# Seven places for rounded weights instead of five, two raw slots fewer, and parts of a LayerNorm on another engine

## The chip, the cores and the metric

The kernel runs on all 8 cores of one Trainium2 chip. Each core has its own instruction streams for TensorE (PE), VectorE (DVE), ScalarE (ACT), GpSimd (POOL) and SyncE (SP), which issues most of the transfers from HBM. The cores don't talk to each other. The metric is the device time in microseconds of the slowest core; lower is better. Before the change it is 851.86 us (median of three runs, 851.07 to 851.93).

## What is computed

One layer on x of 1 x 1024 x 1024 in float32, each core doing 128 of the tokens in the end (and the tokens before them that these need):

```
x = x + 0.5 * SwiGLU_1(RMSNorm(x))
h = RMSNorm(x);  proj = h @ w_in  ->  conv input | q | k | v | two gates
A = pointwise(silu(LayerNorm(depthwise_conv_31(glu(conv input)))))
B = (dilated sliding-window attention, 3 groups x 4 heads, merged) @ attn_w_out
x = x + (sigmoid(g_A) * A + sigmoid(g_B) * B) @ w_o
x = x + 0.5 * SwiGLU_2(RMSNorm(x));   out = RMSNorm(x)
```

## The kernel before, in words

Every product that involves a weight is made of three matmuls of rounded halves: an operand is split into hi (rounded to fp32r) and lo (the rest), and hi*hi, hi*lo and lo*hi are added in PSUM (`products`). So every weight passes four stations, and the order of all of them is written out by hand, engine by engine:

1. **Load.** From the mixer on, the weights come as 154 slabs of 128 x 1024 float32, two to a load of 1 MB. SP issues the 77 loads (0 to 76) in order, each into a raw slot; load d brings slabs 2d and 2d + 1. A load waits until both slabs that lay in its slot have been split (`slab_split`), and SP waits in order. There are 3 raw slots from the start; more are opened once the memory under them is dead (`EXTRA_FROM`, `EXTRA_SLOTS`), 11 in the end.
2. **Round.** ACT copies a slab into a place of `w_hi` (line 1129), once the load has landed and PE has finished with the slab that had the place. There are 5 places, so slab s waits for slab s - 5.
3. **Split.** DVE subtracts: `w_lo` = raw - `w_hi` (line 1444). This frees the raw slot.
4. **Use.** PE waits for `slab_split` and multiplies.

ACT and DVE have other work too, and both put it between the slabs with the same call: `at_slab(s)` first brings rounding (or splitting) up to slab s + 4, which are 5 slabs from s on, and only then goes on to what stands behind it.

```
def at_slab(s):
    split_until(s + N_W)
```

All engines take their instructions in order, so whatever stands behind an `at_slab` waits for the landing of the last slab that it names.

Slabs 52 to 67 are the weights of the gates, 68 to 71 of the attention output, 72 to 79 of the convolution's pointwise product, 80 to 87 of w_o, 88 to 153 of the second feed-forward part. That last part goes in chunks of 512 hidden columns (the last one 256): up and gate product of chunk n (`hidden_chunk`), silu on ACT (`gate_hidden`), product on DVE (`weigh_hidden`), transposes on PE (`turn_hidden`), rounding and splitting of the result (`round_hidden` on ACT at line 1399, `rest_of_hidden` on DVE at line 1865), then the down product (`down_chunk`). The order on PE at the end is: up 4, down 3 (slabs 140 to 143), up 5 (144 to 147), down 4 (148 to 151), down 5 (152 and 153). Down 4 starts with `f2_ready`, which `rest_of_hidden(4)` gives. Ahead of `round_hidden(4)` and `rest_of_hidden(4)` stands `at_slab(144)`, ahead of `gate_hidden(5)` and `weigh_hidden(5)` stands `at_slab(146)`.

The convolution's LayerNorm lies among the slabs of the gates: mean by matmul, subtraction on DVE (1780), square on ACT (1336), mean of squares by matmul, square root on ACT (1342), reciprocal and scaling on DVE (1785, 1787), then eight Silu on ACT, one for each of 8 tiles with its gain and bias (1350), rounding on ACT (1356) and the rest on DVE (1793).

In the w_o part, PE makes the product in quarters of 256 columns, two slabs each (`WO_ORDER`), transposes the last quarter of its input (`turn_mixed(3)`) inside it, and transposes each quarter of the result (`turn_residual`).

The final gain, 0.5 MB, is loaded by POOL's own queue once the gates are made.

Of the kernel before, what the change touches and what calls it, by code (L numbers as in the profile page):

```python
# [27 lines left out]
P = 128  # L28
# [78 lines left out]
WO_ORDER = ((0, 0), (1, 0), (0, 1), (1, 1), (2, 0), (2, 1), (3, 0), (3, 1))  # L107
# [39 lines left out]
EXTRA_FROM = ((S_V[0][3] + N_W) // 2 + N_RAW, (S_GATES + 6 + N_W) // 2 + N_RAW + 2, (S_CONV + N_W) // 2 + N_RAW + 4,  # L147
              (S_WO + N_W) // 2 + N_RAW + 5)
EXTRA_SLOTS = ((3, 4), (9, 10), (5,), (6, 7, 8))
SLOT, LAST_IN_SLOT, LOAD_NUMBER = [], [], []  # L150
_free = list(range(N_RAW))
for _d in range(N_DMAS):
# [4 lines left out]
    _free.append(_slot)  # L157
# [51 lines left out]
def build_block(nc, first_in, x_in, w_slabs, taps_in, consts, slopes_in, dists, final_gain, out):  # L209
    with ExitStack() as ctx:  # L210
# [36 lines left out]
        with ExitStack() as attention:  # L247
# [7 lines left out]
            late_raw = alloc("late_raw", [P, 2, 2 * SLAB], F32, attention)  # L255
# [6 lines left out]
            y = alloc("y", [P, KT, P], F32, attention)  # L262
        with ExitStack() as second:
# [129 lines left out]
        y_act, n_rounded, n_ready = sem("y_act"), sem("n_rounded"), sem("n_ready")  # L393
# [81 lines left out]
        def _(sp):  # L475
# [30 lines left out]
            for d in range(N_DMAS):  # L506
# [67 lines left out]
        def _(pe):  # L574
# [6 lines left out]
            def weights(s, cols):  # L581
                return ring_slab(w_hi, s)[:, cols], ring_slab(w_lo, s)[:, cols]
# [407 lines left out]
            for n, (j, half) in enumerate(WO_ORDER):  # L990
# [1061 lines left out]
```

## Time and profile before

| | |
|---|---|
| median of three runs | 851.86 us |
| the profiled execution | 852.09 us |
| its span, slowest core (core 2) | 850.3 us |
| spans of all cores | 846.3 to 850.3 us |
| PE busy | 834.8 us, 98% |
| DVE busy | 667.3 us, 78% |
| ACT busy | 396.9 us, 47% |
| transfers | 122.07 MB, mean 144 GB/s |

Everything below is told against the profiled execution, whose time is 1.8 us more than its span. PE is busy nearly everywhere; the average over the whole span hides that the transfers are nearly idle for the first two thirds and saturated in the last 110 us. The windows of the trace show this stage by stage, the waits who held PE up, and the chain of waits what the end hung on. Times inside the trace are microseconds from the start of the span.

### The profile page before, as it was taken

The page shows a single profiled execution, that of the slowest core. Times are in us where ns is not written, and L with a number is a line of the kernel's source. Part 1 is how long each engine was busy: PE and PEld are TensorE (multiplying, and loading weights), DVE is VectorE, ACT ScalarE, POOL GpSimd, SP SyncE. Part 2 cuts the span into 40 slices and gives each one's busy share as a digit, 9 for nine tenths or more (in the row PEclk, how much of TensorE's full clock was granted, in tenths as well). Part 3 has the DMA queues.
Part 4 walks back from the last instruction along what each step waited for, and adds up shares of the span by engine and source line. Part 5 has one row for each costly group of instructions (what it writes and reads, how often), then busy time and mean ns, then how long its engine had stood idle before and what let it go on. Part 6 is the DMA issues. An engine that isn't in the chain of part 4 may idle for free.

```text
span 850.3 us, 12404 instructions; the slowest of 8 cores (846.3 to 850.3 us)
## 1 busy us (share of the span) xinstructions
PE 834.8 (98%) x4936; PEld 785.1 (92%) x4936; DVE 667.3 (78%) x975; ACT 396.9 (47%) x498; POOL 27.3 (3%) x23
## 2 busy tenths in 40 slices
PE   7999999999999999999999999999999999899996
PEld 5999999999999999999999989988997888888885
DVE  4889987757677677774876966967999977989986
ACT  5534343414324324421343244364233679698865
POOL 0000000000000000000000531100000000000000
PEclk9999999999999999999999999999999999999998
DMA  8220331411321332141124125558233496999993
GB/s 245 102 101 1 99 94 56 149 50 50 100 86 63 101 93 56 59 140 50 50 79 170 57 97 179 182 207 252 100 115 132 135 303 215 302 338 333 340 334 126
DMA packets 21225, 122.07 MB, mean 144 GB/s; under 512 B 2480, under 2 KB 2736, under 8 KB 9392
## 3 DMA queue, kind: packets, MB, share of 16 engines
q1 hardware_dynamic: 20160, 118.76, 42.9%
q10 hardware_dynamic: 864, 1.99, 0.7%
q0 software_dynamic: 144, 0.52, 0.4%
q8 instruction: 40, 0.66, 0.3%
q14 instruction: 17, 0.14, 0.1%
HBM read 120.74 MB, written 0.52 MB: 143 GB/s over the span
## 4 chain that ended last, share of the span: by engine, by line
PE 78%; DVE 10%; DMA 6%; ACT 3%; issue 2%; SPq 0%; DVEq 0%; ACTq 0%
PE ps L577 10%; PE ps L579 10%; PE ps L578 10%; PE ps L665 9%; PE ps L668 9%; PE ps L669 9%; PE ps L611 6%; PE ps L609 6%; PE ps L607 6%; DMA last_raw<-w_slabs 4%; DVE w_lo L1444 2%; DMA raw<-w_slabs 2%; DVE w_lo L1435 1%; PE ps L858 1%; ACT w_hi L1129 1%
## 5 line engine op out<-in xcount | busy, mean ns | idle before, releaser
L1115 ACT ACTIVATE w_hi<-raw 128x1024 fp32r<-128x1024 f32 (+2 forms) x112 | 101.1, 908 | 159.1 <-PE ps L665 61.6
L1435 DVE TENSOR_TENSOR w_lo<-raw,w_hi 128x1024 fp32r<-128x1024 f32 (+2 forms) x112 | 115.8, 1039 | 50.1 <-ACT w_hi L1115 49.6
L1129 ACT ACTIVATE w_hi<-raw 128x1024 fp32r<-128x1024 f32 x92 | 96.0, 1056 | 84.3 <-PE ps L577 76.2
L1444 DVE TENSOR_TENSOR w_lo<-raw,w_hi 128x1024 fp32r<-128x1024 f32 x92 | 112.2, 1236 | 26.2 <-ACT w_hi L1129 25.4
L607 PE MATMUL ps<-f_hi,w_hi 128*128 128x352 f32 x352 | 112.0, 320 | 0.3 <-DVE x_and_norms L1645 0.3
L609 PE MATMUL ps<-f_lo,w_hi 128*128 128x352 f32 x352 | 112.0, 321 | 0.0
L668 PE MATMUL ps<-h_lo,w_hi 128*128 128x352 f32 x288 | 92.6, 322 | 0.0
L665 PE MATMUL ps<-h_hi,w_hi 128*128 128x352 f32 x288 | 92.6, 322 | 0.0
L669 PE MATMUL ps<-h_hi,w_lo 128*128 128x352 f32 x288 | 92.5, 321 | 0.0
L611 PE MATMUL ps<-f_hi,w_lo 128*128 128x352 f32 x352 | 84.9, 322 | 0.0
L577 PE MATMUL ps<-h_hi,w_hi 128*128 128x288 f32 (+2 forms) x224 | 71.7, 320 | 0.0
L579 PE MATMUL ps<-h_hi,w_lo 128*128 128x288 f32 (+2 forms) x224 | 71.5, 319 | 0.0
L578 PE MATMUL ps<-h_lo,w_hi 128*128 128x288 f32 (+2 forms) x224 | 71.5, 319 | 0.0
L665 PE MATMUL ps<-t_hi,w_hi 128*128 128x352 f32 x216 | 69.6, 322 | 0.0
L669 PE MATMUL ps<-t_hi,w_lo 128*128 128x352 f32 x216 | 69.3, 321 | 0.0
L668 PE MATMUL ps<-t_lo,w_hi 128*128 128x352 f32 x216 | 69.2, 320 | 0.0
L577 PE MATMUL ps<-w_hi,h_hi 128*128 128x512 f32 (+1 forms) x176 | 68.6, 390 | 0.3 <-DVE w_lo L1444 0.3
L579 PE MATMUL ps<-w_hi,h_lo 128*128 128x512 f32 (+1 forms) x176 | 67.0, 381 | 0.0
L1686 DVE SCALAR_TENSOR_TENSOR y<-z,taps,y 128x128 f32<-128x128 f32 x240 | 67.0, 351 | 0.0
L578 PE MATMUL ps<-w_lo,h_hi 128*128 128x512 f32 (+1 forms) x176 | 66.9, 380 | 0.0
L607 PEld LDWEIGHTS ps<-f_hi,w_hi 128*128 128x128 f32 x352 | 66.1, 188 | 0.6 <-DVE x_and_norms L1645 0.6
L609 PEld LDWEIGHTS ps<-f_lo,w_hi 128*128 128x128 f32 x352 | 66.1, 188 | 0.0
(218 smaller groups left out, 1753.1 us busy)
## 6 DMA issues: line engine op xcount, KB each, us to landing
raw<-w_slabs SPq DMA_DIRECT2D x61, 1024.0 KB, 6.3
raw<-w_slabs SPq DMA_DIRECT2D x18, 768.0 KB, 6.7
late_raw<-w_slabs SPq DMA_DIRECT2D x10, 1024.0 KB, 16.2
key_raw<-w_slabs SPq DMA_DIRECT2D x9, 1024.0 KB, 24.4
last_raw<-w_slabs SPq DMA_DIRECT2D x9, 1024.0 KB, 24.9
raw<-w_slabs SPq DMA_DIRECT2D x20, 256.0 KB, 5.2
later_raw<-w_slabs SPq DMA_DIRECT2D x3, 1024.0 KB, 24.6
x_and_norms<-x_in SPq DMA_DIRECT2D x4, 352.0 KB, 13.1
```

The costliest lines, as they stand in the source:

```text
L577: first = pe.matmul(dst, left[0], right[0], start=start, stop=False)
L578: pe.matmul(dst, left[0], right[1], start=False, stop=False)
L579: return first, pe.matmul(dst, left[1], right[0], start=False, stop=stop)
L607: at = pe.matmul(dst[h], hi, m_hi[:, part[h]], start=start, stop=False)
L609: pe.matmul(dst[h], hi, m_lo[:, part[h]], start=False, stop=False)
L611: end = pe.matmul(dst[h], lo, m_hi[:, part[h]], start=False, stop=stop)
L665: at = pe.matmul(dst, hi, m_hi[:, k], start=start and k == 0, stop=False)
L668: pe.matmul(dst, hi, m_lo[:, k], start=False, stop=False)
L669: end = pe.matmul(dst, lo, m_hi[:, k], start=False, stop=stop and k == 3)
L1129: a.activation(ring_slab(w_hi, s), raw_slab(s), ACT.Copy).then_inc(slab_rounded, 1)
L1435: v.tensor_tensor(ringed(w_lo, first, n, wide), staged(d, at, n, wide), ringed(w_hi, first, n, wide).bitcast(F32), ALU.subtract).then_inc( ...
L1444: v.tensor_tensor(ring_slab(w_lo, s), raw_slab(s), ring_slab(w_hi, s).bitcast(F32), ALU.subtract).then_inc(slab_split, 1)
```

## The change

From slab 52 on (the gates) two more places for rounded weights, `later_hi` and `later_lo`, join the five. Rounding slab s then waits for slab s - 7 and `at_slab(s)` goes up to slab s + 6. The place of a slab comes from a table made in advance (`W_SLOT`, `W_EARLIER`); the first use of a new place waits for the last value product (`v_ready`). The memory comes from the raw slots: the two `late_raw` slots are gone, two `value_raw` slots are used once each, `key_raw` has three slots in place of two, and they are opened at other points: three slots at load 35 (once all scores are made), the two that are used once at load 41 (once all attention outputs are made), one at 47, three at 52. Before, two were opened at load 31, two at 36, one at 45, three at 50. In the end there are 10 raw slots in turn in place of 11.

Three smaller things. The LayerNorm's square goes from ACT to DVE, and the gain and bias go from the eight Silu to eight operations on DVE, so that ACT makes one Silu over all 1024 columns. The order of w_o's slabs is changed, and with it the places of `turn_mixed(3)` and `turn_residual`. `x2` and `g2` lie in memory of `mix_a` and `mix`.

Where nothing else is said, "..." marks what is left out.

```diff
-WO_ORDER = ((0, 0), (1, 0), (0, 1), (1, 1), (2, 0), (2, 1), (3, 0), (3, 1))
+WO_ORDER = ((0, 0), (1, 0), (2, 0), (0, 1), (1, 1), (2, 1), (3, 0), (3, 1))
+RESIDUAL_AFTER = (4, 5, 6)
...
-EXTRA_FROM = ((S_V[0][3] + N_W) // 2 + N_RAW, (S_GATES + 6 + N_W) // 2 + N_RAW + 2, (S_CONV + N_W) // 2 + N_RAW + 4,
-              (S_WO + N_W) // 2 + N_RAW + 5)
-EXTRA_SLOTS = ((3, 4), (9, 10), (5,), (6, 7, 8))
+WIDER_FROM = S_GATES
+N_LATER_W = 2
+W_SLOT, W_EARLIER = [], []
+_free = [(_w, None) for _w in range(N_W)]
+for _s in range(N_SLABS):
+    if _s == WIDER_FROM + N_W:
+        _free = [(N_W + _w, None) for _w in range(N_LATER_W)] + _free
+    _w, _earlier = _free.pop(0)
+    W_SLOT.append(_w)
+    W_EARLIER.append(_earlier)
+    _free.append((_w, _s))
...
+def ahead(s):
+    return N_W + (N_LATER_W if s >= WIDER_FROM else 0)
+
+
+EXTRA_FROM = ((S_GATES + 6 + ahead(S_GATES)) // 2 + N_RAW, (S_GATES + 12 + ahead(S_GATES)) // 2 + N_RAW + 3,
+              (S_CONV + ahead(S_CONV)) // 2 + N_RAW + 5, (S_WO + ahead(S_WO)) // 2 + N_RAW + 6)
+EXTRA_SLOTS = ((3, 4, 5), (6, 7), (8,), (9, 10, 11))
+USED_ONCE = (6, 7)
...
-    _free.append(_slot)
+    if _slot not in USED_ONCE:
+        _free.append(_slot)
...
-            late_raw = alloc("late_raw", [P, 2, 2 * SLAB], F32, attention)
+            later_hi = alloc("later_hi", [P, N_LATER_W, SLAB], F32R, attention)
+            later_lo = alloc("later_lo", [P, N_LATER_W, SLAB], F32R, attention)
...
+            value_raw = alloc("value_raw", [P, 2, 2 * SLAB], F32, values)
...
+            x2 = mix_a
+            g2 = mix[:, :].rearrange("p (a b) -> p a b", a=2)
...
-            key_raw = alloc("key_raw", [P, 2, 2 * SLAB], F32, last)
+            key_raw = alloc("key_raw", [P, 3, 2 * SLAB], F32, last)
...
                     if d == EXTRA_FROM[0]:
 
-                        sp.wait_ge(v_ready, sum(BLOCKS))
+                        sp.wait_ge(scores_ready, SLOTS * GROUPS)
                     if d == EXTRA_FROM[1]:
 
-                        sp.wait_ge(scores_ready, SLOTS * GROUPS)
+                        sp.wait_ge(o_ready, SLOTS)
...
-                    if n == 1 and i == 2:
+                    if n == 2 and i == 0:
...
                     end.then_inc(wo_ready, 1)
-                    if j >= 2:
-                        turn_residual(j - 1)
-                elif j == 2:
-                    turn_residual(0)
+                if n in RESIDUAL_AFTER:
+                    turn_residual(RESIDUAL_AFTER.index(n))
...
-                    if s >= N_W:
-
-                        act.wait_ge(slab_used, s - N_W + 1)
+                    if W_EARLIER[s] is not None:
+
+                        act.wait_ge(slab_used, W_EARLIER[s] + 1)
+                    elif W_SLOT[s] >= N_W:
+
+                        act.wait_ge(v_ready, sum(BLOCKS))
                     else:
                         act.wait_ge(granule_used, G_END + 2 * s + 2 - RING)
-                    a.activation(ring_slab(w_hi, s), raw_slab(s), ACT.Copy).then_inc(slab_rounded, 1)
+                    a.activation(slab_hi(s), raw_slab(s), ACT.Copy).then_inc(slab_rounded, 1)
...
-                split_until(s + N_W)
+                split_until(s + ahead(s))
...
-            act.wait_ge(y_centred, 1)
-            a.activation(y_square[:, :, :], y[:, :, :], ACT.Square).then_inc(y_squared, 1)
...
-            act.wait_ge(y_scaled, 1)
-            for i in range(KT):
-                a.activation(y[:, i, :], y[:, i, :], ACT.Silu, scale=vec[:, V_LNG + i:V_LNG + i + 1],
-                             bias=vec[:, V_LNB + i:V_LNB + i + 1]).then_inc(y_act, 1)
+            act.wait_ge(y_biased, KT)
+            a.activation(y[:, :, :], y[:, :, :], ACT.Silu).then_inc(y_act, 1)
...
-                at_slab(S_WO + WO_LAST[j + 1] if j < 3 else S_UP2[0] + 2)
+                at_slab(S_WO + RESIDUAL_AFTER[j] if j < 3 else S_UP2[0] + 2)
...
-                split_until(s + N_W)
+                split_until(s + ahead(s))
...
+            dve.wait_ge(y_centred, 1)
+            v.tensor_tensor(y_square[:, :, :], y[:, :, :], y[:, :, :], ALU.mult).then_inc(y_squared, 1)
...
+            dve.wait_ge(y_scaled, 1)
+            for i in range(KT):
+                v.tensor_scalar(y[:, i, :], y[:, i, :], vec[:, V_LNG + i:V_LNG + i + 1], vec[:, V_LNB + i:V_LNB + i + 1],
+                                ALU.mult, ALU.add).then_inc(y_biased, 1)
```

`slab_hi(s)` and `slab_lo(s)` give the place of slab s from `W_SLOT`.

How this moves instructions. First **DVE in the LayerNorm**, from the maximum of the last head's scores on; before:

```order
L1739 TENSOR_SCALAR neg_max<-denom 128x1 [waits max_made]
L1444 TENSOR_TENSOR w_lo<-late_raw,w_hi 128x1024 [waits slab_rounded] x2
L1780 TENSOR_TENSOR y<-y,ps 128x1024 [waits y_mean_ready]
L1747 TENSOR_TENSOR a_lo<-ps,a_hi 128x128 [waits a_rounded]
L1743 RECIPROCAL denom<-denom 128x1 [waits exp_made]
L1444 TENSOR_TENSOR w_lo<-late_raw,w_hi 128x1024 [waits slab_rounded] x2
L1785 RECIPROCAL ln_rstd<-ln_rstd 128x128 [waits y_rooted]
L1787 TENSOR_TENSOR y<-y,ln_rstd 128x1024 [waits y_inverted]
L1747 TENSOR_TENSOR a_lo<-ps,a_hi 128x128 [waits a_rounded]
L1444 TENSOR_TENSOR w_lo<-raw,w_hi 128x1024 [waits slab_rounded] x3
L1747 TENSOR_TENSOR a_lo<-ps,a_hi 128x128 [waits a_rounded]
L1444 TENSOR_TENSOR w_lo<-raw,w_hi 128x1024 [waits slab_rounded]
```

and with the change:

```order
L1770 TENSOR_SCALAR neg_max<-denom 128x1 [waits max_made]
L1475 TENSOR_TENSOR later_lo<-raw,later_hi 128x1024 [waits slab_rounded] x2
L1811 TENSOR_TENSOR y<-y,ps 128x1024 [waits y_mean_ready]
L1813 TENSOR_TENSOR y_square<-y 128x1024 [waits y_centred]
L1778 TENSOR_TENSOR a_lo<-ps,a_hi 128x128 [waits a_rounded]
L1774 RECIPROCAL denom<-denom 128x1 [waits exp_made]
L1475 TENSOR_TENSOR w_lo<-raw,w_hi 128x1024 [waits slab_rounded] x2
L1818 RECIPROCAL ln_rstd<-ln_rstd 128x128 [waits y_rooted]
L1820 TENSOR_TENSOR y<-y,ln_rstd 128x1024 [waits y_inverted]
L1823 TENSOR_SCALAR y<-y,x_and_norms 128x128 [waits y_scaled]
L1823 TENSOR_SCALAR y<-y,x_and_norms 128x128 x7
L1778 TENSOR_TENSOR a_lo<-ps,a_hi 128x128 [waits a_rounded]
L1475 TENSOR_TENSOR w_lo<-raw,w_hi 128x1024 [waits slab_rounded] x2
```

The square and the eight affine operations are new, and every slab here is the one two numbers further on. Before, the three splits after the scaling are of slabs 66, 67 and 68; now the two are of 68 and 69.

Second, **ACT at the end**, from the silu of chunk 4 (the `ACTIVATE g2`, now in `mix`) to the last rounding of weights; `slab_loaded` with a number is the landing in that raw slot. Before:

```order
L1393 ACTIVATE g2<-ps,row_rstd 128x512 [waits f2_made,gate2_ready]
L1129 ACTIVATE w_hi<-last_raw 128x1024 [waits slab_used,slab_loaded6] x2
L1129 ACTIVATE w_hi<-last_raw 128x1024 [waits slab_used,slab_loaded7] x2
L1129 ACTIVATE w_hi<-last_raw 128x1024 [waits slab_used,slab_loaded8]
L1399 ACTIVATE f2_hi<-ps 128x512 [waits f2_turned]
L1129 ACTIVATE w_hi<-last_raw 128x1024 [waits slab_used,slab_loaded8]
L1129 ACTIVATE w_hi<-raw 128x1024 [waits slab_used,slab_loaded0]
L1393 ACTIVATE g2<-ps,row_rstd 128x256 [waits f2_made,gate2_ready]
L1129 ACTIVATE w_hi<-raw 128x1024 [waits slab_used,slab_loaded0]
L1129 ACTIVATE w_hi<-key_raw 128x1024 [waits slab_used,slab_loaded9] x2
```

and with the change:

```order
L1424 ACTIVATE mix<-ps,row_rstd 128x512 [waits f2_made,gate2_ready]
L1164 ACTIVATE w_hi<-last_raw 128x1024 [waits slab_used,slab_loaded10] x2
L1164 ACTIVATE later_hi<-last_raw 128x1024 [waits slab_used,slab_loaded11] x2
L1164 ACTIVATE w_hi<-key_raw 128x1024 [waits slab_used,slab_loaded5]
L1430 ACTIVATE f2_hi<-ps 128x512 [waits f2_turned]
L1164 ACTIVATE w_hi<-key_raw 128x1024 [waits slab_used,slab_loaded5]
L1164 ACTIVATE w_hi<-raw 128x1024 [waits slab_used,slab_loaded2]
L1424 ACTIVATE mix<-ps,row_rstd 128x256 [waits f2_made,gate2_ready]
L1164 ACTIVATE w_hi<-raw 128x1024 [waits slab_used,slab_loaded2]
```

Before, the rounding of the hidden chunk 4 (`f2_hi` 128x512) stands behind the first slab of load 74, which is in raw slot 8; now it stands behind the first slab of load 75, in raw slot 5. The last silu stood behind load 75 (slot 0) and now stands behind load 76 (slot 2), the last one. DVE has the same order.

Third, **SP's queue** from load 7 to load 49. Before (the first row ends with load 30):

```order
L527 DMA raw<-w_slabs 128x2048 [waits slab_split] x24
L527 DMA late_raw<-w_slabs 128x2048 [waits v_ready]
L527 DMA late_raw<-w_slabs 128x2048
L527 DMA raw<-w_slabs 128x2048 [waits slab_split] x3
L527 DMA key_raw<-w_slabs 128x2048 [waits scores_ready]
L527 DMA key_raw<-w_slabs 128x2048
L527 DMA late_raw<-w_slabs 128x2048 [waits slab_split] x2
L527 DMA raw<-w_slabs 128x2048 [waits slab_split] x3
L527 DMA key_raw<-w_slabs 128x2048 [waits slab_split] x2
L527 DMA later_raw<-w_slabs 128x2048 [waits n_ready]
L527 DMA late_raw<-w_slabs 128x2048 [waits slab_split] x2
L527 DMA raw<-w_slabs 128x2048 [waits slab_split] x2
```

and with the change (the first row ends with load 34):

```order
L561 DMA raw<-w_slabs 128x2048 [waits slab_split] x28
L561 DMA key_raw<-w_slabs 128x2048 [waits scores_ready]
L561 DMA key_raw<-w_slabs 128x2048 x2
L561 DMA raw<-w_slabs 128x2048 [waits slab_split] x3
L561 DMA value_raw<-w_slabs 128x2048 [waits o_ready]
L561 DMA value_raw<-w_slabs 128x2048
L561 DMA key_raw<-w_slabs 128x2048 [waits slab_split] x3
L561 DMA raw<-w_slabs 128x2048 [waits slab_split]
L561 DMA later_raw<-w_slabs 128x2048 [waits n_ready]
L561 DMA raw<-w_slabs 128x2048 [waits slab_split] x2
L561 DMA key_raw<-w_slabs 128x2048 [waits slab_split] x2
```

Load 41 was a plain one that waited for the split of slab 69; now the load that waits for that split is load 40, and 41 and 42 go into fresh slots.

## Rows read from the trace of the kernel before

**Rows 1.** The page: span, and busy time of PE, DVE and ACT.

```profile
span 850.3 us, 12404 instructions; the slowest of 8 cores (846.3 to 850.3 us)
PE 834.8 (98%) x4936; PEld 785.1 (92%) x4936; DVE 667.3 (78%) x975; ACT 396.9 (47%) x498; POOL 27.3 (3%) x23
```

**Rows 2.** Windows: stretch, its length, busy (instructions) by engine, PE clock, DMA share, GB/s.

```profile
693.00:704.00 11.00, 11.00 (x83) 10.33 (x83) 6.36 (x8) 9.02 (x14) 0.00 (x0) 1.00 1.00 308
704.00:707.00 3.00, 3.00 (x20) 2.58 (x19) 2.71 (x4) 2.52 (x5) 0.00 (x0) 1.00 0.72 240
707.00:710.50 3.50, 3.50 (x27) 3.27 (x26) 1.23 (x1) 3.47 (x7) 0.00 (x0) 1.00 0.43 178
714.00:717.50 3.50, 3.43 (x16) 2.48 (x14) 3.50 (x5) 3.50 (x5) 0.72 (x1) 1.00 0.00 0
...
740.00:760.00 20.00, 19.60 (x121) 16.86 (x120) 17.18 (x27) 16.44 (x26) 0.00 (x0) 1.00 1.00 341
760.00:780.00 20.00, 20.00 (x94) 16.47 (x93) 19.77 (x19) 18.15 (x21) 0.00 (x0) 1.00 0.99 326
...
800.00:820.00 20.00, 20.00 (x91) 16.43 (x91) 16.96 (x16) 14.66 (x17) 0.00 (x0) 1.00 1.00 339
```

**Rows 3.** Waits of PE from 700 us on: who for whom, us, times, longest.

```profile
PE ps L959 <- DVE mix L1818: 1.2, 3, 0.9
PE ps L577 <- DVE m_lo L1806: 1.1, 1, 1.1
PE ps L577 <- DVE w_lo L1444: 0.6, 2, 0.3
PE ps L577 <- DVE f_lo L1865: 0.6, 1, 0.6
```

**Rows 4.** The chain that ended last, 801 to 835 us: start, us, what.

```profile
801.52 30.46 DMA last_raw<-w_slabs
...
832.00 1.07 ACT w_hi L1129
...
833.09 1.23 DVE w_lo L1444
834.32 0.61 DVE f_lo L1865
...
834.97 0.50 PE ps L577
```

**Rows 5.** Timeline of ACT, roundings of weights in the last 50 us, with the waits before them.

```profile
803.54 2.19 ACT L1129 ACTIVATE w_hi<-key_raw 128x1024 fp32r<-128x1024 f32 x2 [0.56 <-DMA key_raw<-w_slabs]
...
834.49 1.06 ACT L1129 ACTIVATE w_hi<-raw 128x1024 fp32r<-128x1024 f32 x1
...
836.92 2.01 ACT L1129 ACTIVATE w_hi<-key_raw 128x1024 fp32r<-128x1024 f32 x2
```

**Rows 6.** Timeline of SP: the issue of load 41.

```profile
715.33 0.33 SPq L527 DMA_DIRECT2D raw<-w_slabs  x1
```

**Rows 7.** Timelines of ACT and DVE around the LayerNorm.

```profile
695.88 1.06 ACT L1336 ACTIVATE y_square<-y 128x1024 f32<-128x1024 f32 x1 [1.94 <-DVE y L1780]
...
708.57 3.19 ACT L1350 ACTIVATE y<-y,x_and_norms 128x128 f32<-128x128 f32 x8
...
688.95 1.79 DVE L1733 SCALAR_TENSOR_TENSOR scores_odd<-dist,slopes,ps 128x384 f32<-128x384 f32 x3
...
703.20 0.95 DVE L1785 RECIPROCAL ln_rstd<-ln_rstd 128x128 f32<-128x128 f32 x1 [0.26 <-ACT ln_rstd L1342]
704.19 1.22 DVE L1787 TENSOR_TENSOR y<-y,ln_rstd 128x1024 f32<-128x1024 f32 x1
...
712.74 1.23 DVE L1444 TENSOR_TENSOR w_lo<-raw,w_hi 128x1024 fp32r<-128x1024 f32 x1 [4.23 <-ACT w_hi L1129]
714.09 1.21 DVE L1444 TENSOR_TENSOR w_lo<-raw,w_hi 128x1024 fp32r<-128x1024 f32 x1
```

**Rows 8.** Timeline of DVE: ten operations of the convolution, 128 x 128.

```profile
663.19 2.70 DVE L1686 SCALAR_TENSOR_TENSOR y<-z,taps,y 128x128 f32<-128x128 f32 x10
```

More of the change, by code:

```diff
@@ L262, in build_block @@
             y = alloc("y", [P, KT, P], F32, attention)
+        with ExitStack() as values:
+            alloc("values_place", [P, KEYS + 2 * D_MODEL + 2 * SLOTS * P + 2 * KT * P + 4 * SLAB + 768], F32, values)
+            value_raw = alloc("value_raw", [P, 2, 2 * SLAB], F32, values)
         with ExitStack() as second:
@@ L310, in build_block @@
             mix_a = alloc("mix_a", [P, D_MODEL], F32, last)
+            x2 = mix_a
             mix = alloc("mix", [P, D_MODEL], F32, last)
+            g2 = mix[:, :].rearrange("p (a b) -> p a b", a=2)
             m_hi = alloc("m_hi", [P, KT, P], F32R, last)
             sq_row = alloc("sq_row", [P, 512], F32, last)
-            alloc("ln_place", [P, 2 * KT * 2 * CONV_EACH // 2 + KEYS + P - 3 * D_MODEL - 512], F32, last)
-            key_raw = alloc("key_raw", [P, 2, 2 * SLAB], F32, last)
+            alloc("ln_place", [P, KT * 2 * CONV_EACH + KEYS + P - 3 * D_MODEL - 512], F32, last)
+            key_raw = alloc("key_raw", [P, 3, 2 * SLAB], F32, last)
             m_lo = alloc("m_lo", [P, KT, P], F32R, last)
-            x2 = alloc("x2", [P, D_MODEL], F32, last)
             h2_hi = alloc("h2_hi", [P, KT, P], F32R, last)
             h2_lo = alloc("h2_lo", [P, KT, P], F32R, last)
-            g2 = alloc("g2", [P, 2, 512], F32, last)
         ps = ctx.enter_context(nc.psum_tensor("ps", [P, 8, 512], F32))
@@ L392, in build_block @@
             sem("y_var_ready"), sem("y_rooted"), sem("y_inverted"), sem("y_scaled"))
-        y_act, n_rounded, n_ready = sem("y_act"), sem("n_rounded"), sem("n_ready")
+        y_biased, y_act, n_rounded, n_ready = sem("y_biased"), sem("y_act"), sem("n_rounded"), sem("n_ready")
         gates_ready, gates_kept, half_made = sem("gates_ready"), sem("gates_kept"), sem("half_made")
@@ L421, in raw_slot, with slab_place, slab_hi, slab_lo @@
                 return flat(raw[:, 4 * n:4 * n + 4, :])
-            if n < N_RAW + 2:
-                return late_raw[:, n - N_RAW, :]
-            if n == N_RAW + 2:
+            if n < N_RAW + 3:
+                return key_raw[:, n - N_RAW, :]
+            if n < N_RAW + 5:
+                return value_raw[:, n - N_RAW - 3, :]
+            if n == N_RAW + 5:
                 return later_raw[:, :]
-            if n >= N_RAW + 6:
-                return key_raw[:, n - N_RAW - 6, :]
-            return last_raw[:, n - N_RAW - 3, :]
+            return last_raw[:, n - N_RAW - 6, :]
         def raw_slab(s):
             return raw_slot(s // 2)[:, s % 2 * SLAB:(s % 2 + 1) * SLAB]
-        def ring_slab(w, s):
-            at = (G_END + 2 * s) % RING
-            return flat(w[:, at:at + 2, :])
+        def slab_place(ring, later, s):
+            n = W_SLOT[s]
+            if n >= N_W:
+                return later[:, n - N_W, :]
+            at = (G_END + 2 * n) % RING
+            return flat(ring[:, at:at + 2, :])
+        def slab_hi(s):
+            return slab_place(w_hi, later_hi, s)
+        def slab_lo(s):
+            return slab_place(w_lo, later_lo, s)
         def staged(d, first, n, wide=GRANULE):
@@ L581, in weights @@
             def weights(s, cols):
-                return ring_slab(w_hi, s)[:, cols], ring_slab(w_lo, s)[:, cols]
+                return slab_hi(s)[:, cols], slab_lo(s)[:, cols]
             def cols(k, width=P):
@@ L1354, in _ @@
             at_slab(S_GATES + 13)
-            act.wait_ge(y_act, KT)
+            act.wait_ge(y_act, 1)
             a.activation(n_hi[:, :, :], y[:, :, :], ACT.Copy).then_inc(n_rounded, 1)
@@ L1443, in split_until @@
                     dve.wait_ge(slab_rounded, s + 1)
-                    v.tensor_tensor(ring_slab(w_lo, s), raw_slab(s), ring_slab(w_hi, s).bitcast(F32),
+                    v.tensor_tensor(slab_lo(s), raw_slab(s), slab_hi(s).bitcast(F32),
                                     ALU.subtract).then_inc(slab_split, 1)
@@ L1839, in _ @@
                 if j >= 1:
-                    at_slab(S_WO + WO_LAST[j] if j < 4 else S_UP2[0] + 2)
+                    at_slab(S_WO + RESIDUAL_AFTER[j - 1] if j < 4 else S_UP2[0] + 2)
                     rest_of_h2(j - 1)
```

## The prediction

> **What bounds the kernel now.** I read the page first, then windows, then PE's waits, the chain that ended last, and timelines. The page [rows 1] says that PE is busy 98% of the span. The reader should see there that little is to be won on PE, and not yet what sets the end. The windows [rows 2] show it: from 740 us on the DMA share is 0.99 or 1.00 at 326 to 341 GB/s, and in 714.0 to 717.5 it is 0.00. The stream of loads starts again at 717.5 and doesn't stop. In a window of 20 us there PE makes 91 to 94 matmuls. A slab takes six, so this is some 15.4 slabs, or one load each 2.6 us. The stream is slower: the first slab of load 65 is rounded at 803.54, right after a wait for its landing, that of load 74 at 832.00 [rows 4, 5], so nine loads took 28.46 us, 3.16 us each. What PE has in advance shrinks by half a microsecond with each load.
>
> The chain [rows 4] ends in this. Load 74 lands 30.46 us after its issue (it queues, that is no latency), ACT rounds from 832.00, DVE splits, then splits the hidden chunk 4, and PE starts down 4 at 834.97, which is **2.97 us behind the landing**. PE waited 0.6 us for that [rows 3]. Its other waits from 700 us on are 1.2, 1.1 and 0.6 us, together 2.9 us. So on this core PE and the stream arrive almost together.
>
> **The change: the end.** `at_slab` now names two slabs more. The hidden chunk 4 is split only when the first slab of load 75, no longer of load 74, is rounded and split. Load 75 had landed by 834.49, since its rounding begins there with no wait shown [rows 5]. At 3.16 us a load it would have been 835.2; I take the row. With the same 2.97 us, down 4 starts at 837.46, **2.5 us later** than 834.97 (ends: 2.0, a guess at how much sooner than its rounding it may have landed, and 3.2). The silu of chunk 5 now stands behind load 76, rounded at 836.92 [rows 5]: rounding 1.06, split 1.23 and product 0.5 end at 839.7. PE wants it two slabs and a start, 2.8 us, into down 4, at 840.3. It costs nothing, with 0.6 us to spare. Behind down 4 nothing changes.
>
> **Does the stream come sooner?** More places for rounded slabs free raw slots sooner, but one raw slot is missing. Eleven slots and five places hold 27 slabs, ten and seven hold 27 too. In the steady state load d waits for the same use by PE as before. So only the start of the unbroken stream counts.
>
> - Before: load 41 waits for the split of slab 69, which ends at 715.30 [rows 7]; it is issued at 715.33 [rows 6] and data flow from 717.5 [rows 2], 2.2 us later. From there 36 loads are to come (41 to 76).
> - With the change load 40 waits for that split, and 37 loads are to come. When does it come? DVE has two more splits (1.2 each, less a small overlap: 2.3 us) ahead of the last head's scores, which begin at 688.95 [rows 7]. ACT is rid of the square (1.06) and of its wait of 1.94 in front of it [rows 7], and catches up some 0.7 of this. The square on DVE I price as the scaling of the same shape, 1.22. The reciprocal waits for the square root and starts at 703.20 [rows 7]; it then starts at 704.8. From there: reciprocal 0.95, scaling 1.2, eight affine operations 2.2 (ten of the convolution's take 2.70 [rows 8]), one small split 0.2, and slabs 68 and 69, 2.3. The split of slab 69 ends at 711.7. It is 3.6 us sooner than before, when DVE sat idle 4.23 us behind ACT's eight Silu of 3.19 us [rows 7], which are now one.
> - Load 40 then flows from 711.7 + 2.2 = 713.9, and load 41 can start 3.2 us later, at 717.1 in place of 717.5.
> - The other limit says the same. Raw slots 3 and up open later now, so loads 31 to 34 are spread out; load 34 waits for slab 63, the last one split ahead of those scores, at 691.2 (688.95 + 2.3), and flows from 693.5. Seven loads at the 308 GB/s of that stretch [rows 2], 3.4 us each, are done at 717.3.
>
> So the stream ends 0.2 to 0.4 us sooner; I take **-0.3**. The ends: if the seven loads run at the late rate, 3.16 us each, and slab 69 comes in time for it, they are done at 715.6 and the stream gains 1.9; it cannot start sooner, though it stood idle or half idle before (shares 0.72, 0.43 and 0.00 in [rows 2]). If slab 69 is split no sooner than before, load 40 starts where load 41 did, and it loses 3.2.
>
> The stream's rate is a matter of its own. The rows show 326 to 341 GB/s with the share at 1.00 [rows 2]. The Trainium skill, "DMA: Bandwidth & Descriptors", section Specifications, puts the HBM limit of one core at about 358 GB/s. By that a load would take 2.93 us, an estimate, and the 36 loads would be done 8 us sooner, so that PE alone would set the end. No window here comes near it, though loads queue for 30 us.
>
> **What is hidden.** The new order in w_o gives the transpose of the last mixed quarter two products more time, and its split a whole slab more. The waits of 0.9 and 1.1 us [rows 3] go, and with DVE no longer late from the Silu so do most of the others, 2.9 us in all. Against this, head 2's softening begins two splits later, which I think holds PE up twice by 0.3 us. PE is then ready for down 4 some 2.3 us sooner than it was, but has nothing to work with: the landing of load 75 covers the whole gain. So do the silus of chunks 3 and 4, which now stand behind loads 66 and 72 and make PE wait some 1 to 2 us at the transposes; the cover is the 5 us between PE and the work of load 75, and without it they would cost that much. The same cover hides the two short waits. The gain's load on POOL's queue moves with the gates, and is the same size.
>
> **The sum.** 852.09 + 2.5 - 0.3 = 854.3 us for an execution like the profiled one. This was 0.23 us above the median, so I forecast **854.1 us**. A difference under 0.2% (1.7 us) can't be told from none here.
>
> **The rivals.**
>
> - *It cancels out.* The stream ends 1.5 to 3 us sooner, because slab 69 is split before 711 or the rate before 717 is that of the late stretch. Against it stands the limit of seven loads above. For it: the slowest core need not be the one with the latest stream, and on a core where load 75 lands earlier the wait is shorter. 852.1 us, chance 0.25.
> - *Faster: PE sets the end.* Then the 2.9 us of waits and the 0.6 us ahead of down 4 are gone, less the 0.6 us of new waits: 851.86 - 2.9 = 849.0 us. It decides once load 75 has landed by 829.2, since PE is ready at 832.1: 5.3 us sooner than now. For it: deeper buffers are there to shield PE, and ACT and DVE do get more slack. Against it: the share of 1.00, and 3.16 us a load. Chance 0.14. The skill's 358 GB/s would bring it about too, and the rate seen speaks against it.
> - *Slower still: the loads start late.* The LayerNorm's additions on DVE (1.2 and 2.2 us) push slab 69's split back to where it was. The stream is then 3.2 us later than before, and 852.09 + 2.5 + 3.2 gives about 857.5 us. It decides once DVE is over 3 us later than in my sum. Chance 0.06.
> - The forecast: chance 0.55.
>
> **How the numbers follow.** The range leaves out most of the second and the third rival: 850.5 to 856.4 us. The forecast's own range, from the ends 2.0 to 3.2 for the wait and -1.3 to +0.5 for the stream, is 852.6 to 855.6. Slower by over 0.2% (above 853.6): 0.46 of the forecast, 0.06 of the last rival, 0.02 of the first: 0.54. Faster (under 850.2): 0.13 and 0.02: 0.15. The rest, 0.31, is within 0.2%.
>
> **What would show it.** In the changed profile PE should wait some 3 to 5 us for `f_lo` ahead of down 4, with the chain running from a landing (load 75) through one rounding, one split and `f_lo` to PE, 3 us in all. The waits of line 959 and of `m_lo` in the w_o part should be gone. The DMA share should be near 1 from 694 us on, with about 1 us of idle at most around 713, and load 76 should land within 1 us of before. Slab 69's split should end near 711.7. The prediction is wrong if PE has no wait at down 4, if the last load lands 2 us or more sooner, or if slab 69 is split after 714.

## The result, and the profile after

The changed kernel took 854.97 us in the median of all its executions, against 851.89 us. In some executions two or more cores show a lower granted clock and end over 1.5% later; ratios leave these executions out, and where cores 6 and 7 of a profile are in that state, it is read on cores 0 to 5. The ratio is **1.0035, 95% interval 1.0024 to 1.0047**, or 3.0 us slower. Two later comparisons of the same pair, on two chips, gave 1.0014 (1.0001 to 1.0026) and 1.0013 (1.0003 to 1.0024), 1.1 to 1.2 us slower. So the kernel is slower in all three, and the size changes from one comparison to the next. I forecast 2.2 us slower.

The profiled execution took 859.05 us, the longest of those that the ratio counts, so it shows more than the usual loss. First the page and the spans of the cores, with the mean granted clock of PE:

```profile
span 857.1 us, 12405 instructions; the slowest of 8 cores (847.3 to 857.1 us)
PE 837.6 (98%) x4936; PEld 788.5 (92%) x4936; DVE 670.6 (78%) x984; ACT 393.6 (46%) x490; POOL 27.4 (3%) x23
```

```profile
core 2: 852.1 us, clock 0.996
core 3: 849.0 us, clock 0.998
core 4: 850.3 us, clock 0.996
core 5: 857.1 us, clock 0.995
core 6: 852.8 us, clock 0.996
core 7: 847.3 us, clock 0.999
```

Core 2, which I had read before, went from 850.3 [rows 1] to 852.1. Which core is late changes with the execution: load 75 landed at 836.3 on core 5 here and at 831.3 before the change, on core 7 at 829.1 and at 833.1. The waits of PE on core 2 from 700 us on, as in [rows 3]:

```profile
PE ps L1079 <- DVE raw L1896: 1.7, 1, 1.7
PE ps L1019 <- DVE mix_a L1874: 1.6, 2, 1.3
PE ps L611 <- DVE f_lo L1902: 1.4, 1, 1.4
PE ps L611 <- DVE m_lo L1843: 0.2, 1, 0.2
```

Its chain, as in [rows 4]:

```profile
805.79 28.06 DMA key_raw<-w_slabs
833.85 0.02 issue
833.88 1.08 ACT w_hi L1164
834.96 0.02 issue
834.98 1.23 DVE w_lo L1475
836.20 0.61 DVE f_lo L1902
836.81 0.04 issue
836.86 0.50 PE ps L611
```

This DMA is load 75. It lands at 833.85 and down 4 starts at 836.86: a rounding, a split and `f_lo`, 3.0 us, where 2.97 stood behind load 74 before. Down 4 is 1.9 us later than at 834.97.

Windows, as in [rows 2]:

```profile
710.00:714.00 4.00, 4.00 (x28) 3.65 (x28) 3.92 (x5) 3.96 (x6) 0.00 (x0) 1.00 0.94 381
714.00:717.50 3.50, 3.50 (x17) 2.85 (x16) 3.50 (x4) 3.50 (x6) 0.64 (x1) 1.00 0.87 274
```

The share of 0.00 in 714 to 717.5 is now 0.87. DVE's timeline around the LayerNorm, as in [rows 7]:

```profile
705.23 0.95 DVE L1818 RECIPROCAL ln_rstd<-ln_rstd 128x128 f32<-128x128 f32 x1 [0.27 <-ACT ln_rstd L1375]
706.22 1.23 DVE L1820 TENSOR_TENSOR y<-y,ln_rstd 128x1024 f32<-128x1024 f32 x1
707.48 2.14 DVE L1823 TENSOR_SCALAR y<-y,x_and_norms 128x128 f32<-128x128 f32 x8
709.74 2.35 DVE L1475 TENSOR_TENSOR w_lo<-raw,w_hi 128x1024 fp32r<-128x1024 f32 x2
```

Slab 69's split ends at 712.09; I had 711.7.

**Core 5, the slowest,** shows what I had not thought of. Its PE waited 3.0 us for the same `f_lo`, from 836.3 to 839.3. Windows: busy time (instructions) of PE, PEld, DVE, ACT and POOL, then PE's granted clock, DMA share, GB/s.

```profile
830.00:835.00 5.00, 4.96 (x43) 4.99 (x44) 2.39 (x3) 2.11 (x4) 0.00 (x0) 1.00 0.90 356
835.00:840.00 5.00, 2.02 (x14) 1.72 (x13) 4.92 (x5) 4.56 (x6) 0.00 (x0) 0.83 0.09 36
840.00:845.00 5.00, 5.00 (x15) 3.83 (x13) 1.90 (x3) 1.16 (x2) 0.00 (x0) 0.50 0.00 0
845.00:850.00 5.00, 5.00 (x23) 4.16 (x23) 2.17 (x3) 1.87 (x3) 0.00 (x0) 0.98 0.01 3
...
836.30:838.20 1.90, 0.02 (x1) 0.00 (x0) 1.82 (x2) 1.87 (x3) 0.00 (x0) 1.00 0.06 26
838.30:839.30 1.00, 0.00 (x1) 0.01 (x1) 1.00 (x3) 1.00 (x2) 0.00 (x0) 0.52 0.00 0
```

The last two windows lie inside the wait: the granted clock falls while PE stands idle. Down 4 starts at 839.30, right behind the wait, and the clock is 0.50 from 840 to 845: 1.2 GHz in place of 2.4. PE makes 15 matmuls there, where the next window has 23. From the first product of down 4 to that of down 5 this core takes 8.5 us; core 2 takes 5.8.

### The profile page after: what moved, and what is told of

Same layout as the page of the kernel before. It is cut to its first block, busy times and chain, and to the rows that moved or that the text cites. A ratio compares the mean times of both kernels' runs of the same rounds, so it can differ in the third digit from the quotient of the medians.

```text
span 857.1 us, 12405 instructions; the slowest of 8 cores (847.3 to 857.1 us)
## 1 busy us (share of the span) xinstructions
PE 837.6 (98%) x4936; PEld 788.5 (92%) x4936; DVE 670.6 (78%) x984; ACT 393.6 (46%) x490; POOL 27.4 (3%) x23
## 3 DMA queue, kind: packets, MB, share of 16 engines
q1 hardware_dynamic: 20160, 118.76, 41.8%
## 4 chain that ended last, share of the span: by engine, by line
PE 74%; DVE 10%; DMA 10%; ACT 3%; issue 2%; ACTq 0%; SPq 0%; DVEq 0%
PE ps L699 9%; PE ps L702 9%; PE ps L703 9%; PE ps L611 8%; PE ps L613 8%; PE ps L612 8%; DMA key_raw<-w_slabs 6%; PE ps L643 6%; PE ps L645 6%; PE ps L641 6%; DVE w_lo L1475 3%; DMA x_and_norms<-x_in 2%; DMA raw<-w_slabs 2%; DVE later_lo L1475 1%; PE ps L892 1%
## 5 line engine op out<-in xcount | busy, mean ns | idle before, releaser
L1164 ACT ACTIVATE w_hi<-raw 128x1024 fp32r<-128x1024 f32 x86 | 89.5, 1056 | 84.6 <-PE ps L611 75.9
L1475 DVE TENSOR_TENSOR w_lo<-raw,w_hi 128x1024 fp32r<-128x1024 f32 x86 | 105.1, 1238 | 24.0 <-ACT w_hi L1164 23.6
L645 PEld LDWEIGHTS ps<-f_hi,w_lo 128*128 128x128 f32 x352 | 61.4, 188 | 0.0
L611 PE MATMUL ps<-w_hi,h_hi 128*128 128x512 f32 (+1 forms) x154 | 59.6, 387 | 0.0
L613 PE MATMUL ps<-w_hi,h_lo 128*128 128x512 f32 (+1 forms) x154 | 58.4, 379 | 0.0
## 6 DMA issues: line engine op xcount, KB each, us to landing
x_and_norms<-x_in SPq DMA_DIRECT2D x4, 352.0 KB, 11.8
```

Source lines behind the costliest of these rows:

```text
L611: first = pe.matmul(dst, left[0], right[0], start=start, stop=False)
L613: return first, pe.matmul(dst, left[1], right[0], start=False, stop=stop)
L645: end = pe.matmul(dst[h], lo, m_hi[:, part[h]], start=False, stop=stop)
L1475: v.tensor_tensor(slab_lo(s), raw_slab(s), slab_hi(s).bitcast(F32), ALU.subtract).then_inc(slab_split, 1)
```

## The experiments

Each kernel ran beside the kernel before, in three sets of four; sets 1 and 2 ran on one chip, set 3 on another.

| kernel | ratio to before | 95% interval |
|---|---|---|
| set 1: end_as_before | 0.9987 | 0.9975 to 0.9999 |
| before_end_later | 1.0014 | 1.0001 to 1.0027 |
| fill | 1.0006 | 0.9994 to 1.0018 |
| end_further | 1.0058 | 1.0034 to 1.0082 |
| set 2: after_again | 1.0014 | 1.0001 to 1.0026 |
| x2_sooner | 0.9997 | 0.9983 to 1.0011 |
| near_x2 | 0.9971 | 0.9960 to 0.9982 |
| before_ln | 0.9977 | 0.9965 to 0.9988 |
| set 3: after_third | 1.0013 | 1.0003 to 1.0024 |
| fill_again | 1.0005 | 0.9995 to 1.0016 |
| five_places | 0.9980 | 0.9970 to 0.9989 |
| before_wo | 1.0005 | 0.9995 to 1.0015 |

0.001 is 0.85 us. Differences of one row to another of about 0.0015 or less can't be told from none.

**Only the old end.** The three `at_slab` calls of the hidden loop, on ACT and on DVE, take their number from a table with a row for each of the chunks 1 to 5; the last three entries that are used are 5 in place of 7.

```
+AHEAD2 = ((7, 7, 7), (7, 7, 7), (7, 7, 7), (7, 7, 5), (5, 5, 0))
-                at_slab(S_UP2[n] + (4 if n == 1 else 0))
+                split_until(S_UP2[n] + (4 if n == 1 else 0) + AHEAD2[n - 1][0])
```

> The changed kernel, but at the last hidden chunk ACT and DVE work only five slabs ahead again, as in the kernel before; seven places, raw slots, LayerNorm and w_o order stay as changed. My theory (the split of hidden chunk 4 stands behind load 75 in place of load 74, and nothing else costs): PE's wait for f_lo ahead of down 4 falls from 1.1 to 3.0 us over the cores to under 0.6 us, down 4 starts about 2 us sooner, the granted clock of the last 15 us stays at 0.99 or 1.00 on all cores, and the time is 851.0 to 852.0 us, ratio to the kernel before 0.999 to 1.000. Rival (places, slots or late loads are the cause): the time stays at 854 to 855 us, ratio 1.003 to 1.004.

0.9987: the loss is gone, and a gain of 1.1 us is left. No core waits 0.2 us or more for `f_lo`, and the clock stays at 1.00 until the end of down 4. So the two slabs more at the end, which are one load, cost all that the change loses, and the rest of the change is not slower. Against the 1.0014 of the changed kernel in the next set on the same chip it is 2.3 us; I had put +2.5.

**Only the new end,** in the kernel before: the table is all 5, with (7, 7, 0) last.

> The kernel before, but at the last hidden chunk ACT and DVE work seven slabs ahead, as in the changed kernel; nothing else is changed. My theory: f_lo of hidden chunk 4 then stands behind load 75, PE waits 2 to 3.5 us for it, and the time is 853.9 to 855.2 us, ratio 1.0025 to 1.004. Rival (the cost lies in the changed places, slots or loads): no difference, 851.9 us, ratio within 0.999 to 1.001.

+1.2 us, half of what I expected, and on most cores for another reason. Only core 5 waits long for `f_lo` (2.1 us); the other seven wait 0.4 to 0.5 us. On these seven down 4 then takes 6.4 us in place of 5.7, and 0.4 us of this is shown as a wait for the last hidden chunk, at the transposes of line 1048. Core 7:

```profile
PE ps L578 <- DVE f_lo L1866: 0.4, 1, 0.4
PE ps L1048 <- DVE raw L1860: 0.4, 1, 0.4
```

On core 7 the rounding ahead of `f_lo` follows PE in the chain, with no landing between (start, us, what):

```profile
829.09 0.13 PE ps L578
829.22 0.02 issue
829.24 0.02 ACTq L1127
829.25 0.04 issue
829.30 1.07 ACT w_hi L1130
```

Load 75 had landed there at 825.6, 3.7 us before that rounding. With five places slab 150 wants the place of slab 145, so PE itself releases it; with seven it wants that of slab 143. On six of the eight cores down 4 starts 3.6 to 6.7 us behind load 75, where a landing that binds leaves 3.0. So the 0.4 and 0.7 us, together about the +1.2, are what seven slabs ahead cost with five places. The changed kernel doesn't have this cost, and the run doesn't price its end.

**A longer wait.** The first entry of the last row is 9: down 4 stands behind load 76.

> The changed kernel, but at the last hidden chunk ACT and DVE work nine slabs ahead before they round and split hidden chunk 4, so that down 4 stands behind the first slab of load 76, the last one. My theory: load 76 lands 2.4 us after load 75 (836.3 and 833.9 on the core read), so PE waits 2.4 us longer, 3.5 to 5.5 us in all, and time grows by 2.4 us, to 857.4 us; if an idle time of over 3 us makes the clock fall on every core, by 2.5 to 3 us more at most, to 860. Rival (the wait is covered by something later, or the stream's end alone sets the end): 855 us, no change.

1.0058: it grows, by 3.7 us over 1.0014, with a wide interval, as few executions count. The waits for `f_lo` on cores 0 to 5 are 2.9 to 5.1 us. On five of these six the clock fell behind them. On core 4 it did not, after 3.3 us (one window of core 1, then of core 4):

```profile
835.00:840.00 5.00, 3.10 (x7) 2.51 (x8) 2.22 (x3) 1.78 (x3) 0.00 (x0) 0.67 0.00 0
...
835.00:840.00 5.00, 5.00 (x24) 4.11 (x23) 1.56 (x2) 1.87 (x3) 0.00 (x0) 1.00 0.01 3
```

**Work in the wait.** Five matmuls ahead of the wait, into a bank that nobody reads:

```
+                if n == 4:
+                    for _ in range(5):
+                        pe.matmul(bank(HIDDEN_BANKS[0][0]), h2_hi[:, 0], weights(S_UP2[5] + 3, slice(0, 512))[0], start=True, stop=True)
```

> The changed kernel, with five more matmuls of 512 columns (about 1.2 us) on PE between the up projection of the last hidden chunk and its wait for f_lo; their result goes to a bank that nobody reads. Theory A (the clock falls because PE stands idle before down 4, and this is the part of the loss that my sum lacked): the wait shrinks by 1.2 us on each core, the clock stays at 0.97 or more from 830 to 850 us on all cores, and the slowest core gains 1 to 1.5 us: 853.4 to 854.0 us, ratio to the kernel before 1.0015 to 1.0025. Theory B (the clock's fall has nothing to do with the idle time): some cores still show 0.5 to 0.8 in a window of 5 us after 835, and the time stays at 854.5 to 855.5 us. Where a core waits less than 1.2 us, the extra work costs it up to 0.1 us.

> The changed kernel a third time. It stood at 1.0035 of the kernel before on the first chip and at 1.0014 on the second; here it is the partner of the next kernel. I expect between the two, 1.0015 to 1.0035. Theory A (the clock's fall behind the wait is part of the loss): over 0.001 above the next kernel, which fills the wait with work. Theory B (only the wait itself costs): the same as the next kernel within 0.0005.

> The changed kernel with five more matmuls of 512 columns ahead of the wait for f_lo, again, on the same chip as the changed kernel itself. Down 4 can start no sooner than in the changed kernel (landing of load 75 and 3.0 us). Theory A: no core shows 7 us or more from down 4 to down 5, and the time is 1 to 2 us under that of the changed kernel: 1.0005 to 1.0015 of the kernel before. Theory B: no difference to the changed kernel.

In both profiles of the kernel with the five matmuls no core showed a fallen clock ahead of the end, and none took 7 us from down 4 to down 5. On core 4 of the first (PE's timeline), the five matmuls and the 0.6 us left of the wait:

```profile
832.26 1.31 PE L1085 MATMUL ps<-w_hi,h_hi 128*128 128x512 f32 x5
834.18 0.50 PE L611 MATMUL ps<-later_hi,f_hi 128*128 128x512 f32 x1 [0.60 <-DVE f_lo L1905]
```

But these two executions put theory A to no test. The last product of up 5 ends at 832.43 on this core, so without the five matmuls PE would have waited 1.75 us, and that is the most of all fourteen cores read. Behind waits as short as these the clock fell in no profile (next paragraph). Where PE still waits, down 4 starts 3.0 us behind load 75, as without the matmuls. The times are 1.0006, below the 1.0015 to 1.0025 that I had given it, and 1.0005, against 1.0014 and 1.0013 for the changed kernel; the last is just under the 1.0015 to 1.0035 that I expected of it. This is 0.7 us in the direction of theory A, less than I asked for, and the intervals overlap. Whether work in the wait keeps the clock stays open.

What the traces of the other kernels show is the tally. I count waits for `f_lo` ahead of down 4 on all cores read. Behind 15 waits of 1.8 to 5.1 us the clock fell 11 times; behind 23 of 0.2 to 1.7 us, never. But the length alone doesn't decide. Cores 5 and 7 of the third run of the changed kernel both waited 1.9 us (windows of core 5, then core 7):

```profile
830.00:835.00 5.00, 3.14 (x22) 2.71 (x21) 3.75 (x5) 4.32 (x6) 0.00 (x0) 1.00 0.18 74
835.00:840.00 5.00, 5.00 (x18) 3.93 (x17) 2.52 (x4) 2.14 (x3) 0.00 (x0) 0.66 0.00 0
...
830.00:835.00 5.00, 3.13 (x21) 2.66 (x20) 4.36 (x5) 4.53 (x6) 0.00 (x0) 1.00 0.18 75
835.00:840.00 5.00, 5.00 (x25) 4.09 (x24) 2.62 (x4) 2.17 (x4) 0.00 (x0) 1.00 0.02 3
```

Where it fell, down 4 took 7.2 to 7.5 us in place of 5.8 (8.5 on core 5 above): some 1.6 us more, which comes on top of the wait. In this third profile the two slowest cores, 5 and 3, with 850.4 and 849.3 us, are those where it fell, and the next one has 849.0 us. So the clock costs this execution up to 1.4 us, an estimate from these spans; how much of the loss it makes over many executions isn't measured.

**The changed kernel again.**

> The changed kernel once more, so that it stands on the same chip as the three others of this set. 1.003 to 1.004 of the kernel before; PE's wait ahead of down 4 is 1 to 3 us on every core, and on those cores where it is longest (some two or three of eight) the granted clock falls below 0.9 in a window of 5 us behind it, and down 4 takes over 7 us from its first slab to down 5 in place of 5.8.

1.0014, less than I expected. There are `f_lo` waits of 0.2 to 1.6 us on five of cores 0 to 5, none on core 3, and no fallen clock behind them. Load 75 landed at 829.4 on the mean of these six cores, as in the third run (829.3), but at 832.3 in the first profile. The stream was 2 us later there against the first product of slab 48 too. This fits the larger loss in the first comparison: later load, longer waits, clock. With one profile each it isn't shown. Why the stream was later there stays open.

**LayerNorm alone,** in the kernel before: the square and the eight scalings on DVE and the single Silu of the diff, nothing else.

> The kernel before, with only LayerNorm's parts of the change: the square on DVE, scale and bias as eight DVE operations, one Silu of ACT in place of eight. Five places, eleven raw slots and the order in w_o stay. Theory: DVE's idle time of 4.23 us behind the Silu goes, slab 69 is split about 2 us sooner (713.3 in place of 715.3), the stream starts about 2 us sooner, and PE's three waits of 1.3 us for mix and 1.1 for m_lo in the w_o part mostly go. PE then sets the end on all cores: 0.5 to 2.5 us faster than before, ratio 0.997 to 0.9995. Rival (the waits of the w_o part come from its order and not from LayerNorm; the stream is limited by its seven loads ahead): within 0.3 us of before.

0.9977, 2.0 us faster: this part is worth most. Counted from the first product of slab 48, load 41 lands 2.1 us sooner and the first product of slab 88 comes 1.9 us sooner (means over six cores). PE's waits from 700 us on, which were 3.5 us in [rows 3], are 1.8 us on core 2, and there is none for `f_lo`:

```profile
PE ps L577 <- DVE m_lo L1808: 1.1, 1, 1.1
PE ps L959 <- DVE mix L1820: 0.4, 1, 0.4
PE ps L577 <- DVE w_lo L1440: 0.3, 1, 0.3
```

The `m_lo` wait, which I had said would mostly go with this part, stayed. The best kernel with all parts, 0.9971, can't be told from this one.

**The order in w_o alone.**

```
-WO_ORDER = ((0, 0), (1, 0), (0, 1), (1, 1), (2, 0), (2, 1), (3, 0), (3, 1))
+WO_ORDER = ((0, 0), (1, 0), (2, 0), (0, 1), (1, 1), (2, 1), (3, 0), (3, 1))
+RESIDUAL_AFTER = (4, 5, 6)
```

> The kernel before, with only the order of the products in w_o and of the transposes behind it as in the change. My prediction held that the 0.9 and 1.1 us of PE's waits in the w_o part go, and that this is hidden on the slowest core, where load 74 holds down 4. Theory: the waits of line 959's transposes for mix and of m_lo fall from 2.3 us to under 1 us, a wait of up to 1.3 us for x2 may come in their place, and the time is 0 to 0.8 us under before, ratio 0.9990 to 1.0000. Rival (PE sets the end before as well, as on six of the eight cores of the profiled run): 1.5 to 2 us faster, 0.9975 to 0.9983.

1.0005, half a thousandth above my range, and the waits explain it (core 2):

```profile
PE ps L986 <- DVE x L1836: 1.6, 2, 1.4
PE ps L960 <- DVE mix L1817: 0.6, 2, 0.4
PE ps L578 <- DVE m_lo L1805: 0.2, 1, 0.2
```

`m_lo` fell from 1.1 to 0.2, and a wait of 1.4 for `x2` came in, with DVE only five slabs ahead. The order moves a wait, it doesn't remove one.

**Taking out that wait.** With the old end, DVE makes each quarter of `x2` two slabs sooner:

```
-                    at_slab(S_WO + WO_LAST[j])
+                    split_until(S_WO + WO_LAST[j] + 5)
```

> The variant with the old end (five slabs ahead at the last hidden chunk), and DVE also makes each quarter of x2 five slabs ahead in place of seven, so two slabs sooner in its queue. This is for PE's wait of 1.3 us for x2 at the transposes of the first quarter, which I had not forecast. Theory: with the old end PE waits for nothing from 750 us on, so PE sets the end, and every idle microsecond taken out before it comes back: the waits of 1.6 us at those transposes fall to 0.3 or less, and the time is 1.3 us under that of the old end alone, 848.5 to 849.3 us, ratio to before 0.9965 to 0.9978. Rival (the stream of loads sets the end there too): the wait goes, PE then waits the same 1.3 us for a late slab or for f_lo, and the ratio stays at 0.9987.

The wait fell from 1.6 to 0.5 us, but the time did not follow: 0.9997, after 0.9987 for the old end alone, which is no difference. PE now waits for the hidden chunks, which are weighed behind a landing (load 66 or 72). Here core 5:

```profile
PE ps L1080 <- DVE raw L1897: 2.0, 1, 2.0
PE ps L1020 <- DVE mix_a L1875: 0.5, 1, 0.5
```

Such waits of 1.3 to 2.7 us in all stand on cores 0, 2 and 5, so my theory (nothing but PE sets the end there) fell on three of six cores. The rival had the right kind of thing, a late load, at another place.

> Like the last, and the hidden chunks 1 to 4 are also taken five slabs ahead in place of seven, and the last one only four, so that f_lo of chunk 4 stands behind load 73 and not behind load 74. If PE sets the end on all cores with the old end: this only removes waits of up to 0.6 us for the hidden chunks, 0 to 0.4 us faster than the last kernel, ratio 0.9960 to 0.9975. If load 74 still binds on the slowest core: 0.5 to 1 us faster than the last. If the seven slabs ahead had shielded PE from late splits: PE shows new waits for w_lo or later_lo, and it is slower than the last by their sum.

Its table is `((5, 5, 5), (5, 5, 5), (5, 5, 5), (5, 5, 5), (4, 4, 0))`. 0.9971, 2.5 us faster than before and the lowest ratio of all. The waits at line 1080 are gone on all six cores. The table changes two things at once, but no core of the last kernel waited for `f_lo`, so its last row had no wait to remove there. On core 5 the chain, 4257 pieces, is led by PE (its first line, by line of the kernel):

```profile
by line: PE ps L612 11.0%; PE ps L614 11.0%; PE ps L613 11.0%; PE ps L700 9.5%; PE ps L703 9.5%; PE ps L704 9.4%; PE ps L646 8.5%; PE ps L644 8.5%; PE ps L642 8.4%; DVE w_lo L1476 1.9%; DMA raw<-w_slabs 1.4%; issue 1.1%; PE ps L893 1.0%; DV
```

So places for rounded slabs may be deep, but the steps that PE waits for should stand behind only the slabs that they need.

**What the two more places are worth.** LayerNorm's parts, the order in w_o and the same hidden loop, with five places and eleven raw slots:

> The kernel before (five places, eleven raw slots) with LayerNorm's parts and the order in w_o of the change, and hidden chunk 4 split one slab sooner (four slabs ahead at the last hidden chunk). Against the version with seven places, sooner x2 and the same end, which had 0.9971, it tells what the two more places are worth. Theory (the places are worth nothing: both hold 27 slabs, and the stream starts with slab 69's split, which two slabs fewer ahead of the last head's scores make sooner): 0.9960 to 0.9975. Rival (the places shield PE from late splits in w_o and the hidden chunks): new waits of PE for w_lo, 1 us or more in all, 0.9980 to 1.0000.

0.9980, against 0.9971 with seven places: as times not told apart. The traces do tell them apart, and not as my theory had it. Counted from the first product of slab 48 (means of six cores), PE reaches slab 60 after 41.1 us here and 41.8 with seven places, so the places cost 0.7 us at the last heads' scores. But from slab 88 to 96 it takes 11.8 us here and 11.2 there, and in the w_o part the waits for `x2` are 1.6 us here and 0.4 to 0.5 there, though both make `x2` five slabs ahead. In all PE is at slab 96 after 103.8 us here and 102.6 with seven places. So the rival is nearer: the places, or the slots that go with them, shield PE, though mostly from the wait for `x2` and not from late splits. Load 41 lands 64.1 us after slab 48's first product here, 66.6 with seven places and ten raw slots, 66.4 in the kernel before.

## Why the prediction was right, and where it missed

- **The end (+2.5).** Right in mechanism: load 75 in place of 74, 3.0 us from landing to PE. On core 2 down 4 came 1.9 us later, of a stream 0.6 sooner. The old end alone took out 2.3 us (0.9987 against 1.0014) or more. The new end in the kernel before cost 1.2 us, but with five places this is mostly another cost, as told above.
- **The stream (-0.3).** Load 75 was 0.6 us sooner on core 2, and slab 69's split was 0.4 us off my time. That it stays small was right; the sign isn't shown. Over cores 0 to 5 load 75 landed 1.7 us later than before in this execution (832.3 against 830.6) and 1.2 and 1.4 us sooner in the two later ones. The landing of load 41, counted from slab 48, shows two parts that nearly cancel: LayerNorm on DVE brings it 2.1 us forward, and the places and slots take some 2.4 us back. Which of the two, the slabs more ahead of the scores or the raw slot less (ten in turn in place of eleven, one less and not two), wasn't separated.
- **The wait of 3 to 5 us ahead of down 4: missed.** It was 1.1 to 3.0 us over the cores, 1.4 on core 2. The step that failed is "PE is then ready some 2.3 us sooner". Counted from the first product of slab 48, PE was ready for down 4 some 1.4 us sooner, on the cores that don't wait for hidden chunks; core 2, with its wait of 1.7 us at line 1079, was 0.2 us later. The waits at line 959 went, but one of 1.3 us for `x2` came, which I had not seen: in the new order the first quarter's transposes stand only one slab behind its last product, and not two.
- **The silus of chunks 3 and 4.** Forecast 1 to 2 us at the transposes, measured 1.7 on core 2, hidden as said. With the cover gone this cost is real: the waits at line 1080 are what the traces show between 0.9997 and 0.9971.
- **The two waits of 0.3 us** at the softening: the trace shows one, of 0.2 us, but PE is 0.7 us later at slab 60, counted from slab 48, which is about their sum.
- **What the sum lacked:** the granted clock behind the wait, 1.6 us on the cores where it fell. The core that ended last in the profiled run was one of these. It may be why +3.0 us of the first comparison exceeds my 2.2; that was not separated. That 2.2 lies between the measured 1.1 and 3.0 is in part luck: the wait was sized too long, and the clock had no term.
- **The rivals.** "Faster" asked for load 75 by 829.2, with PE ready at 832.1. Load 75 did land near 829.4 in the later profiles, on the mean of six cores, but PE was ready at 831.5 and 831.1 there, which is sooner too, and load 75 with its 3.0 us still came last on most cores: 1.1 to 1.2 us of loss stayed. The kernel with only LayerNorm's parts is what this rival described: no wait for `f_lo`, 2 us faster. The late start of the loads didn't come.

## What to carry to other kernels

A lookahead counted in slabs is used both for "how far may ACT and DVE work ahead" and for "behind what does this small step stand". Widening the first silently widens the second. Here two slabs come with each load, so two slabs more put one more landing ahead of the small step, in a stretch where the loads are the slower side: give such steps their own number. And when a wait is taken out, look for where PE catches up with the next load before booking the gain.

## What I had not expected of the hardware

The price of PE's idle time can be more than its length. Behind waits of 1.8 us and more ahead of down 4 the granted clock fell 11 times in 15; on the worst core PE made 15 matmuls in 5 us where 23 to 25 are usual. It also fell once behind a wait at the transposes, on core 0 of the version with the sooner `x2` (2.0 us, up to 827.2; window):

```profile
825.00:830.00 5.00, 3.04 (x18) 2.80 (x17) 4.33 (x5) 2.64 (x4) 0.00 (x0) 0.78 0.96 341
```

Two cores with the same wait of 1.9 us went different ways, so the wait alone does not foretell it. The Trainium skill, "TensorE: Matmul & The Clock Gate", section "What's actually happening", says that the array's clock is gated between 1.2 and 2.4 GHz by how busy PE has lately been. The trace agrees in direction, with 0.50 on core 5 after 1.0 and a wait of 3.0 us. Each core's stream also lands at its own time: load 75 at 829.1 to 836.3 over the eight cores of one execution of the changed kernel.

The loads came no faster in any variant: 305 to 353 GB/s in the windows of 20 us from 740 to 820, on all cores of all profiles. The Trainium skill, "DMA: Bandwidth & Descriptors", section Specifications, puts the HBM limit of one core at about 358 GB/s. No window of 20 us reaches it, though the window of 4 us from 710 above shows 381.
